# Sixteen-bit weight copies of a two-layer encoder: written over four tiles for layer 0, cast from DRAM to DRAM for layer 1

## The edit

The copies of layer 0 are stored in tiles 1 to 4 in place of tile 0: `keep_tile` gives each unit its tile (a sixth of them tile 1, a third tile 2, a third tile 3, a sixth tile 4), and a unit is loaded from float32 up to and with that tile. The copies of layer 1 are written by 62 DMAs from DRAM to DRAM with a cast, 20 per tile in the "gu" part of tiles 4 to 7 (2 in tile 7), on GpSimd's queue, one behind a weight load; tile 9 then loads 16-bit copies as the other tiles of its layer do, and stores nothing. Folds 4 to 7 (layer 1) move from tile 0 to tiles 2 to 5, with `o0` as scratch; their results go straight into the copies. In tile 0 all six x blocks are loaded at once (buffers `xs`, `xr`, `om`), the loads at the start are issued in another order, and in every tile the slot loads behind "out" and "d1" are issued ahead of the last block's `rstd`.

```diff
-FIRST_TILES = (0, N // 2)
+CONVERT_FROM = 4
+FOLD_TILES = (2, 3, 4, 5)
...
+def keep_tile(kind, i):
+    return (1, 2, 2, 3, 3, 4)[(unit_place(kind, i) + (0 if kind in ("in", "gu") else 46)) % 6]
+def converted_units():
+    return ([("in", i) for i in range(24)] + [("out", i) for i in range(4)] + [("gu", j) for j in range(JC)]
+            + [(f"d{half}", i) for half in range(2) for i in range(6)])
...
-    w16 = nc.dram_tensor("w16", [DEPTH, 62, 128, 2048], BF16).ap()
-    folded = nc.dram_tensor("folded", [DEPTH, KC, 128, 1024], F16).ap()
+    w_f16 = nc.dram_tensor("w_f16", [DEPTH, 46, 128, 2048], F16).ap()
+    w_bf16 = nc.dram_tensor("w_bf16", [DEPTH, 16, 128, 2048], BF16).ap()
...
-        fold_in = [hid[:, 4 * i:4 * i + 4, :].rearrange("p a b -> p (a b)").bitcast(F16) for i in range(2)]
-        fold_out = [hid[:, 8 + 4 * i:12 + 4 * i, :].rearrange("p a b -> p (a b)").bitcast(F16)[:, 0:2048] for i in range(2)]
-        fold_wp = [hid[:, 16 + i, :].bitcast(F16)[:, 0:512] for i in range(2)]
+        def x_buf(n, b):
+            return xs[b % 2] if n > 0 else (xs + xr + om)[b]
+        def scratch(q):
+            if q < 4:
+                both = hid[:, 8 * (q % 2):8 * (q % 2) + 8, :].rearrange("p a b -> p (a b)")
+            else:
+                both = o0[:, :, :].rearrange("p a b -> p (a b)").bitcast(BF16)
+            both = both.bitcast(F16)
...
-                        if n == 0 and c + 2 < 8:
+                        if n == 0 and c < 2:
                             fold(c + 2)
+                        if n in FOLD_TILES and c == 3:
+                            fold(4 + n - FOLD_TILES[0])
...
                     u = unit_no[(kind, n, i)]
                     s = u % NS
                     e.wait_ge(slot_loaded[s].sem, slot_loaded[s].at(u))
-                    nel = unit_size(kind, i)
-                    e.dma_start(out=w16[TILES[n].layer, unit_place(kind, i)][:, 0:nel], in_=slots[s][:, 0:nel]).then_inc(
+                    e.dma_start(out=kept(0, kind, i), in_=in_slot(s, kind, unit_size(kind, i))).then_inc(
                         slot_stored[s].sem, slot_stored[s].tick(u, 16))
             for b in range(len(blocks(TILES[0].w))):
                 norm1_squares(0, b)
...
                     e.wait_ge(pe_done.sem, pe_done.at(("used", u - NS)))
-                    if units[u - NS][1] in FIRST_TILES:
+                    if TILES[units[u - NS][1]].layer == 0 and units[u - NS][1] == keep_tile(units[u - NS][0], units[u - NS][2]):
                         e.wait_ge(slot_stored[s].sem, slot_stored[s].at(u - NS))
                 nel = unit_size(kind, i)
-                if n not in FIRST_TILES:
-                    e.dma_start(out=slots[s][:, 0:nel], in_=w16[l, unit_place(kind, i)][:, 0:nel]).then_inc(
+                if l == 1 or n > keep_tile(kind, i):
+                    if (kind, n, i) == ("in", N // 2, 0):
+                        e.wait_ge(converted.sem, converted.at("all"))
+                        for b in range(2):
+                            e.wait_ge(fold_stored[b].sem, fold_stored[b].at(6 + b))
+                    e.dma_start(out=in_slot(s, kind, nel), in_=kept(l, kind, i)).then_inc(
                         slot_loaded[s].sem, slot_loaded[s].tick(u, 16))
                 elif kind == "in" and i % 3 == 2:
-                    q = l * 4 + i // 6
-                    e.wait_ge(fold_stored[q % 2].sem, fold_stored[q % 2].at(q))
-                    e.dma_start(out=slot16(s)[:, 0:1024], in_=folded[l, i // 3]).then_inc(
...
+            def convert(k):
+                if k < 62:
+                    kind, i = converted_units()[k]
+                    nel = unit_size(kind, i)
+                    if kind == "in" and i % 3 == 2:
+                        e.dma_start(out=kept(1, kind, i)[:, 1024:2048], in_=w_in[1, i, 1]).then_inc(
+                            converted.sem, converted.tick("all", 16))
+                    elif kind == "in":
+                        e.dma_start(out=kept(1, kind, i).rearrange("p (a b) -> p a b", a=2),
+                                    in_=w_in[1, i].rearrange("a p b -> p a b")).then_inc(converted.sem, converted.tick("all", 16))
+                    else:
+                        src = {"gu": w_gu, "out": w_out, "d0": w_d, "d1": w_d}[kind][1]
+                        src = src[int(kind[1]), i] if kind[0] == "d" else src[i]
+                        e.dma_start(out=kept(1, kind, i), in_=src[:, 0:nel]).then_inc(converted.sem, converted.tick("all", 16))
             def after(kind, n, i):
...
+            load(0)
             load_fold(0)
-            load_gain(0, 0)
-            load_fold(1)
-            load(0)
             e.wait_ge(dve_done.sem, dve_done.at("mhalf"))
             for b, (a, nr) in enumerate(blocks(TILES[0].w)):
                 norm1_rstd(0, b)
                 if b == 1:
                     load(1)
-                    load(2)
                 if b == 3:
-                    load(3)
-            for u in range(4, NS):
+                    load_fold(1)
+            for u in range(2, NS):
                 load(u)
             load_fold(2)
             load_fold(3)
...
                     for b, (a, nr) in enumerate(bl):
+                        if b == len(bl) - 1:
+                            for i in range(4):
+                                after("out", n, i)
                         rstd(1, n, b, nr, 4 * EPS)
                         if b >= 1:
                             rstd(2, n, b - 1, bl[b - 1][1], EPS)
                     rstd(2, n, len(bl) - 1, bl[-1][1], EPS)
-                    for i in range(4):
-                        after("out", n, i)
...
+                        if CONVERT_FROM <= n < N // 2 - 1 and j % 11 != 10:
+                            convert((n - CONVERT_FROM) * 20 + j - j // 11)
                         if n + 1 < N and j % 3 == 1 and j // 3 < len(blocks(TILES[n + 1].w)):
...
-                if b >= 2:
+                if n > 0 and b >= 2:
...
             for b in range(nb0):
                 turn(("h", 0, b), h_turned, h_t)
-                if b + 2 < nb0:
-                    load_xs(0, b + 2)
-                if b % 2 == 1 and b < 4:
-                    store_fold(b // 2)
...
```

More of the change, by code:

```diff
@@ L80, in unit_place @@
 def unit_place(kind, i):
-    return {"in": 0, "out": 24, "gu": 28, "d0": 50, "d1": 56}[kind] + i
+    return {"in": 0, "gu": 24, "out": 0, "d0": 4, "d1": 10}[kind] + i
+def keep_tile(kind, i):
[3 more added lines that the diff above has]
+            + [(f"d{half}", i) for half in range(2) for i in range(6)])
 def all_units():
@@ L159, in build_once @@
     xr_no = {x: i for i, x in enumerate(xr_order)}
-    names = ["pe_done", "act_done", "dve_done", "pool_done", "consts"]
+    names = ["pe_done", "act_done", "dve_done", "pool_done", "consts", "converted"]
     names += [f"slot_loaded{i}" for i in range(NS)] + [f"{k}{i}" for k in ("fold_loaded", "fold_stored") for i in range(2)]
@@ L200, in build_once @@
             sig[n].sem = es.enter_context(nc.semaphore(n))
-        pe_done, act_done, dve_done, pool_done, consts = (sig[n] for n in names[:5])
+        pe_done, act_done, dve_done, pool_done, consts, converted = (sig[n] for n in names[:6])
         gains_loaded = [sig[f"gains_loaded{i}"] for i in range(4)]
@@ L208, in build_once, with kept, in_slot @@
         xr_loaded, om_stored = ([sig[f"{k}{b}"] for b in range(3)] for k in ("xr_loaded", "om_stored"))
+        def kept(l, kind, i, nel=None):
+            nel = nel or unit_size(kind, i)
+            return (w_f16 if kind in ("in", "gu") else w_bf16)[l, unit_place(kind, i)][:, 0:nel]
+        def in_slot(s, kind, nel):
+            return (slot16(s) if kind in ("in", "gu") else slots[s])[:, 0:nel]
         def slot16(i):
@@ L225, in col0 @@
             return HB + t.in_off
-        fold_in = [hid[:, 4 * i:4 * i + 4, :].rearrange("p a b -> p (a b)").bitcast(F16) for i in range(2)]
-        fold_out = [hid[:, 8 + 4 * i:12 + 4 * i, :].rearrange("p a b -> p (a b)").bitcast(F16)[:, 0:2048] for i in range(2)]
-        fold_wp = [hid[:, 16 + i, :].bitcast(F16)[:, 0:512] for i in range(2)]
+        def x_buf(n, b):
[6 more added lines that the diff above has]
+            both = both.bitcast(F16)
+            return both[:, 0:2048], both[:, 2048:2560], both[:, 2560:4608]
         def tensor_program(e):
@@ L272, in fold @@
                             i = e.matmul(p[:, i4 * 256:i4 * 256 + 256],
-                                         lhsT=fold_in[q % 2][:, uc * 1024 + k * 128:uc * 1024 + k * 128 + 128],
-                                         rhs=fold_wp[q % 2][:, uc * 256:uc * 256 + 256],
+                                         lhsT=scratch(q)[0][:, uc * 1024 + k * 128:uc * 1024 + k * 128 + 128],
+                                         rhs=scratch(q)[1][:, uc * 256:uc * 256 + 256],
                                          start=(uc == 0), stop=(uc == 1))
@@ L364, in norm1_squares @@
                     e.wait_ge(pool_done.sem, pool_done.at(("r", 0, n - 1, b)))
```

(85 more changed lines are left out.)

## What the kernel has to compute

```python
def encoder_layer(x, w_in, pool_w, pool_scale, conv_w, w_out, w_ffn_gate, w_ffn_up, w_ffn_down,
                  g_pre_mix, g_post_mix, g_pre_ffn, g_post_ffn):
    h = rmsnorm(x, g_pre_mix)
    u = jnp.einsum('bsd,dc->bsc', h, w_in)            # 1024 -> 6144 columns
    # u = [u_pool, b_gate, c_gate, v, ga, gb], each 1024 wide
    y_a = multiscale_pool_branch(u_pool, pool_w, pool_scale)   # centred means, then a 256x256 product per group
    y_b = short_conv_branch(b_gate, c_gate, v, conv_w)
    m = jax.nn.sigmoid(ga) * y_a + jax.nn.sigmoid(gb) * y_b
    x = x + rmsnorm(jnp.einsum('bsd,de->bse', m, w_out), g_post_mix)
    f = rmsnorm(x, g_pre_ffn)
    hid = jax.nn.silu(jnp.einsum('bsd,df->bsf', f, w_ffn_gate)) * jnp.einsum('bsd,df->bsf', f, w_ffn_up)
    return x + rmsnorm(jnp.einsum('bsf,fd->bsd', hid, w_ffn_down), g_post_ffn)
# two layers, each with its own float32 weights, over x_prompt (2 x 8192 rows) and x_sample (16 x 2048 rows)
```

## The kernel as it stood

| | |
|---|---|
| time, 3 runs | 5667.23 us median, 5607.25 to 6393.64 |
| the profiled execution | 5587.75 us; span of its slowest core 5586.2 us |
| PE busy | 5206.2 us (93%) |
| DVE, POOL, ACT busy | 43%, 24%, 22% |
| PE clock granted, mean of this core | 0.974 |
| DMA, 840 to 1400 us (tiles in the middle of layer 0) | share 0.57; PE busy 536.52 of 560 us |
| loads of 16-bit copies (`slot<-w`) | 960, 512 KB each, median 4.2 us to landing |
| stores of copies (`w<-slot`) | 120 of 512 KB, median 10.5 us to landing |

### One profiled run, no edit

The page is one execution under the profiler, slowest core; times in us unless marked ns, Lnnn a source line. Parts: engine busy times, 40 slices in busy tenths (PEclk is TensorE's granted clock), DMA queues, the critical chain, the costliest instruction groups (busy, mean ns, idle before and its releaser), DMA issues.

```text
span 5586.2 us, 86859 instructions; the slowest of 8 cores (5506.4 to 5586.2 us)
## 1 busy us (share of the span) xinstructions
PE 5206.2 (93%) x32444; PEld 3188.6 (57%) x32444; DVE 2388.2 (43%) x2715; ACT 1216.0 (22%) x1971; POOL 1368.1 (24%) x2465
## 2 busy tenths in 40 slices
PE   5579899989999999999998899999999999999999
PEld 3345465756465656556564545666655656564655
DVE  3315344444535353535453352535354535344442
ACT  2111222222222222221212121222222122222221
POOL 2212222221312222222332121222222222222131
PEclk9789999999999999999999899999999999999999
DMA  9994846464554646373789866373737374746453
GB/s 202 203 195 128 220 137 192 153 191 144 160 169 147 199 146 201 119 207 109 219 214 224 182 161 202 123 229 123 226 97 213 132 208 137 208 131 194 132 177 129
DMA packets 475596, 961.28 MB, mean 172 GB/s; under 512 B 248528, under 2 KB 249584, under 8 KB 475184
## 3 DMA queue, kind: packets, MB, share of 16 engines
q0 software_dynamic: 167584, 584.33, 36.4%
q1 hardware_dynamic: 289744, 307.42, 21.0%
q10 hardware_dynamic: 17856, 63.97, 3.4%
HBM read 801.97 MB, written 169.08 MB: 174 GB/s over the span
## 4 chain that ended last, share of the span: by engine, by line
PE 81%; DMA 10%; POOL 3%; DVE 2%; issue 2%; ACT 1%; SPq 0%; another core or an unknown queue 0%; ACTq 0%; DVEq 0%; POOLq 0%
PE pair L260 64%; PE pair L290 12%; PE pair L331 4%; DMA slot<-w 4%; DMA w<-slot 2%; DMA xs<-x 1%; POOL rst L667 1%; POOL ssq L665 1%; DVE om L461 1%; ACT junk L357 1%; DMA xs<-xin 1%; DVE ht L461 1%; DMA slot<-w_d 1%; DMA h_t<-ht 1%; DVE om L464 0%
## 5 line engine op out<-in xcount | busy, mean ns | idle before, releaser
L260 PE MATMUL pair<-h_t,slot 128*128 128x384 f16 (+4 forms) x13824 | 2027.9, 310 | 63.1 <-DMA h_t<-ht 51.6
L260 PE MATMUL pair<-f_t,slot 128*128 128x320 f16 (+2 forms) x12672 | 1868.0, 311 | 129.2 <-ACT tmp L447 52.5
L260 PEld LDWEIGHTS pair<-h_t,slot 128*128 128x128 f16 x13824 | 1355.4, 98 | 732.0 <-issue 66.9
L260 PEld LDWEIGHTS pair<-f_t,slot 128*128 128x128 f16 x12672 | 1245.3, 98 | 751.7 <-issue 140.8
L634 POOL DMA_DIRECT2D slot<-w x992 | 537.3, 543 | 2676.0 <-PE pair L260 2222.3
L290 PE MATMUL pair<-slot,hid 128*128 128x512 bf16 x4268 | 964.1, 387 | 131.9 <-DMA slot<-w 86.3
L464 DVE TENSOR_TENSOR hid<-pair,tmp 128x640 bf16<-128x640 f32 (+2 forms) x396 | 343.3, 870 | 1340.4 <-PE pair L260 1247.8
L290 PEld LDWEIGHTS pair<-slot,hid 128*128 128x128 bf16 x4268 | 421.2, 99 | 666.8 <-issue 194.8
L447 ACT ACTIVATE tmp<-pair 128x640 f32<-128x640 f32 (+2 forms) x396 | 292.9, 741 | 1441.2 <-PE pair L260 1287.4
L411 ACT ACTIVATE mix<-pair 128x768 f32<-128x768 f32 (+4 forms) x288 | 214.5, 745 | 774.6 <-PE pair L260 774.6
L461 DVE SCALAR_TENSOR_TENSOR om<-pair,rst,g_post 128x1024 f32<-128x1024 f32 (+1 forms) x194 | 196.8, 1014 | 433.2 <-POOL rst L667 428.4
(11 more groups left out here) (45 smaller groups left out, 1760.9 us busy)
## 6 DMA issues: line engine op xcount, KB each, us to landing
slot<-w POOLq DMA_DIRECT2D x960, 512.0 KB, 4.2
w<-slot ACTq DMA_DIRECT2D x120, 512.0 KB, 10.5
xmid<-om SPq DMA_DIRECT2D x96, 512.0 KB, 3.0
xr<-xmid SPq DMA_DIRECT2D x96, 512.0 KB, 7.3
xr<-xin SPq DMA_DIRECT2D x48, 512.0 KB, 8.1
x<-om SPq DMA_DIRECT2D x48, 512.0 KB, 5.9
xr<-x SPq DMA_DIRECT2D x48, 512.0 KB, 6.6
yout<-om SPq DMA_DIRECT2D x48, 512.0 KB, 5.0
```

The costliest lines, as they stand in the source:

```text
L260: i = e.matmul(p[:, a * 512:a * 512 + hw], lhsT=w[:, k * 128:k * 128 + 128], rhs=rhs[:, k, a * hw:a * hw + hw], start=(k == 0), stop=(k == ...
```

## Expected

TensorE was taken to bound the kernel except where weights are cast and stored (tiles 0 and 9). 90 + 60 - 45 = 105 us gained, about 5480 us from a profiled 5588; predicted 5490 us, range 5420 to 5600 us.

## On the chip

New time over old: 1.0222, so slower.

The changed kernel took 5710.89 us (median of 4, 5707.17 to 5734.19); its time is 1.0222 times that of the kernel before, 95% interval 1.0155 to 1.029: 2.2% slower, though the interval leaves open whether by more than 2%. The profiled execution took 5734.19 us, its slowest core 5732.6 us.

A forecast was written before the change was run, and what follows sets the result against it.

The forecast's parts named there:

- Tile 0, forecast 90 us gained: Tile 0: without the 76 us of stores and half of the folds it ends near 330 us, 90 us gained.
- 315 us of DMA for the tile: Tile 0: of 420 us of DMA, 76 us of stores and some 25 us of folds go; 315 us are left.
- Tile 9, forecast 60 us gained: Tile 9: becomes like the others; of 63 us idle some 20 stay, the clock gives back some 15: 60 gained.
- Cast loads in tiles 1 to 3, forecast 40 us lost: Tiles 1 to 3: bursts around "out" and the down product come late, 15 us each in tiles 1 and 2, 10 in 3.
- Conversions, forecast 5 us in each of three tiles: Tiles with 20 conversions: 5 us lost in each.
- 60 us of DMA for 20 conversions: Tiles with 20 conversions: 60 us of DMA, at about 3 us per cast unit as an upper bound.
- slower outcome: Conversions ahead of weight loads, cast loads in tiles 1 to 3: TensorE starved 40 to 50 us a tile; over 2% slower 0.06.
- about 45: Whole kernel: the losses in tiles 1 to 3 and in tiles with 20 conversions, together about 45 us.

## Review

### Why the prediction was wrong

The kernel was forecast at 5490 us, about 2% faster, and took 5711 us, 2.2% slower. The gains were sized well. Two costs decided the outcome: the casts from DRAM to DRAM that write the copies of layer 1 (the conversions), 133 us in tiles 4 to 7 instead of the 15 allowed for them, and the loads of weights into slots that were moved ahead of `rstd` (the step on GpSimd that ends a row normalisation), 78 us, which the sum left out. (All sizes here are of core 6, whose span went from 5586.2 to 5691.9 us. "Gu" is the part of a tile with the gate and up products.)

- **Tile 0, forecast 90 us gained: right.** Without the stores there tile 1 starts at 322.7 us instead of 416.8, and with the slot loads in their old order at 329.0. The forecast left 315 us of DMA for the tile; the trace shows 281 (322.7 us at a share of 0.87). No run takes apart the edits that meet in this tile: the stores, the folds, the x blocks and the order of the first loads.
- **Tile 9, forecast 60 us gained: right.** Reading ready 16-bit copies it takes 289.1 us instead of 342.3: 53 us.
- **Cast loads in tiles 1 to 3, forecast 40 us lost: right.** With the slot loads in their old order these tiles took 933.6 us against 899.4: 34 us.
- **Conversions, forecast 5 us in each of three tiles: the step that failed.** The forecast had 60 us of DMA for 20 conversions, 3 us each, overlap with a whole tile. But all 20 are issued in its "gu" part. In tile 5 that part lasted 101 us before, with a DMA share of 0.74, so some 26 us of DMA were free. After, it lasted 156 us at a share of 1.00, and the next tile began 19 us later still. The price per unit was only a little low: by the packets in the trace the 20 conversions, 19 units' bytes, took 66 us, 3.5 us per unit. In the full queues other transfers took longer too: the 256-byte packets of the transposes, 25.4 us of DMA in this part instead of 9.9. Tile 4 fits: 43 us were free in its "gu" part (115.7 us at a share of 0.63), the conversions took 51 us there, and the part grew by 8 us. With the old order of slot loads, tiles 4 to 7 took 1336.5 us instead of 1203.9, the last cast loads of layer 0 and two folds (pool weights multiplied into "in" weights) included. With the same conversions spread over the whole tile they took 1242.9 us: the crowding in "gu" was worth 94 of the 133 us.
- **How that reached TensorE.** Not through late weights, as the forecast had it for its slower outcome, but through the next tile's rows (x blocks): they landed after 35 us instead of 4.5, ScalarE stood 56.4 us at their squares, and the silu queued behind them kept TensorE waiting. Which transfer is late is not the root of it: with the conversions cut into half-columns, and the old order of slot loads, x blocks landed after some 16 to 18 us, TensorE waited for weights instead, and the kernel took 5649.59 us in a single execution, no better than 5641.36 with the old order alone.
- **Slot loads ahead of `rstd`, not priced at all: the second failure.** The sum has no term for this reordering and gives no reason for leaving it out. Putting the old order back alone brought the ratio from 1.0222 to 1.007 (core 6: 5613.9 us, 78 us less). The new order alone in the old kernel made that 1.0223 times slower. Issued earlier, these seven to ten loads of a tile meet the transposes into `f_t`, with which "gu" starts, and the residual loads (`xr`) that SyncE issues behind those: the median transpose of layer 1 took 9.7 us to land instead of 4.5. TensorE was spared 40.2 us of waiting for slots in the down product (3500 to 5500 us), and "gu" even began a little sooner after "out"; but it now waited 27.4 us for `f_t` and 37.8 us for VectorE, which stood 77.3 us at the residual sums. So the "gu" products of tiles 10 to 16 took 787.6 us instead of 737.4.
- **The sum as measured:** tile 0 -88, tile 9 -55, tiles 1 to 3 +34, tiles 4 to 7 +133, the rest +4, all with the old order: +28 us; the new order +78; together +106, which is the difference of the spans (5691.9 - 5586.2).
- **A slip in the forecast's sum.** Its own losses, 15 + 15 + 10 and three times 5, make 55 us, not "about 45"; by them it would have said about 5500 us.
- **The slower outcome that was named, 5710 us,** has the measured time, but only half of its mechanism: conversions in two tiles cost 52 and 63 us, a little more than its 40 to 50, and the clock fell to 0.82 in "gu"; but cast loads in tiles 1 to 3 cost 5 to 22 us each, and the reordering was not in it. That the time fits is in part luck.

With both costs mended, the change does gain: with the old order and the conversions spread over the tile, the slowest core of one die took 5514 to 5525 us, against 5569 to 5603 us under the kernel before, some 1.2% less. The other die gives no comparison.

What stays open: why the new order cost core 6 119 us in the old kernel and 78 us in the changed one; how much of its cost is not DMA but GpSimd, which issues four of the loads before the last `rstd` of "out" (in tile 14 that `rstd` ended 7.6 us after the last "out" product instead of 4.7); and how much of the conversions' price is the length of their packets. With rows of 4,096 bytes in place of packets of 32,768 bytes the ratio was 1.0029 (1.0001 to 1.0056) against 1.007 (1.0035 to 1.0104); TensorE's idle time in the "gu" parts of tiles 5 and 6 fell by 13 and 8 us on core 6, but the x blocks still landed after 31 us.

### What to carry to other kernels

Set the time of added transfers against the free DMA time of the stretch in which they are issued, not of the whole loop: here 26 us were free in "gu" and 66 were asked for, while the tile as a whole had room. A load that is issued earlier is not a free gain when it shares the DMA engines with a transfer that starts the next phase; look which of the two ends last. And find out what waits behind a late transfer on an engine that works in order: a block needed only for the next tile delayed this tile's silu, and a late residual load delayed VectorE's work on "gu".

### What the runs showed of the hardware that was not expected

- A conversion from DRAM to DRAM whose two sides are contiguous went in 16 packets of 32,768 bytes, of 3.4 us each on average in the "gu" part of tile 5 and 3.6 in that of tile 6. With 64 unused elements per row it went in rows of 4,096 bytes. Written as two half-columns, with the halves ahead of the rows in the pattern, it brought 19,574 packets of 4 bytes in 90 us, at some 23 ns each; why is not known.
- Packets of 256 bytes (the transposes) took 30 ns each in the "gu" part of tile 5 before, 86 ns with the long packets (1782 to 1938 us), and 31 ns again with the conversions in rows, at a DMA share of 1.03. The Trainium skill (DMA: Bandwidth & Descriptors, section "Queues, rings and completion order") says that a DMA engine goes round its queues "at *packet* granularity". By that rule long packets in one queue hold up short ones in others, if the profile's packets are what the page means, which no run here shows. The packet times agree with it; the landing times hardly do, since without the long packets the transposes of that stretch still took a median of 29.3 us to land.
